# Hybrid layer (gated DeltaNet, RWKV-7, sliding-window attention): series of transposes in twos behind a half tile

**Profile.** How to read it: one execution, slowest core, us unless ns; L and a number is a source line. 1 busy time by engine, 2 the same in 40 slices (tenths; PEclk the granted TensorE clock), 3 DMA queues, 4 the chain that set the end, 5 groups by cost and what they waited for, 6 DMA issues and landing times. The chain is left out here.

```text
span 1867.5 us, 28780 instructions
## 1 busy us (share of the span) xinstructions
PE 1818.1 (97%) x11396; PEld 1492.7 (80%) x11396; DVE 1155.1 (62%) x1332; ACT 676.2 (36%) x1146; POOL 603.8 (32%) x429
## 2 busy tenths in 40 slices
PE   8999999999999999899989989999999999999996
PEld 7778888877788888788867768888888888888885
DVE  3756666767419930377768642967566666565576
ACT  3435434335321121265642131243333333444250
POOL 1211222221122332244415482665555554500000
PEclk9999999999999999899999999999999999999998
DMA  6345674235673376377665464134544445488562
GB/s 173 51 105 138 148 183 126 56 85 139 169 189 93 105 163 205 120 217 237 176 211 170 137 206 123 79 102 136 192 146 150 155 158 187 144 287 289 182 223 113
DMA packets 383029, 292.75 MB, mean 157 GB/s; under 512 B 170764, under 2 KB 314764, under 8 KB 380848
## 3 DMA queue, kind: packets, MB, share of 16 engines
q1 hardware_dynamic: 307328, 236.87, 43.1%
q10 hardware_dynamic: 75568, 54.04, 10.2%
HBM read 195.84 MB, written 94.98 MB: 156 GB/s over the span
## 5 line engine op out<-in xcount | busy, mean ns | idle before, releaser
L158 PE MATMUL bank<-xhi,w_hi 128*128 128x512 f32 x976 | 387.8, 397 | 1.8 <-POOL w_lo L446 0.9
L160 PE MATMUL bank<-xhi,w_lo 128*128 128x512 f32 x976 | 380.7, 390 | 0.0
L159 PE MATMUL bank<-xlo,w_hi 128*128 128x512 f32 x976 | 379.9, 389 | 0.0
L446 POOL TENSOR_TENSOR w_lo<-w_raw,w_hi 128x1024 fp32r<-128x1024 f32 x61 | 167.9, 2753 | 576.5 <-ACT w_hi L813 576.5
L158 PEld LDWEIGHTS bank<-xhi,w_hi 128*128 128x128 f32 x976 | 183.3, 188 | 41.8 <-issue 4.0
L160 PEld LDWEIGHTS bank<-xhi,w_lo 128*128 128x128 f32 x976 | 183.2, 188 | 39.3
L159 PEld LDWEIGHTS bank<-xlo,w_hi 128*128 128x128 f32 x976 | 183.4, 188 | 38.4 <-issue 1.8
L1924 POOL TENSOR_TENSOR ff_ring_lo<-ff_w_sums,ff_ring_hi 128x512 fp32r<-128x512 f32 x88 | 125.7, 1429 | 73.7 <-ACT ff_ring_hi L2202 73.4
L1924 POOL TENSOR_TENSOR ff_ring_lo<-ff_raw,ff_ring_hi 128x512 fp32r<-128x512 f32 x66 | 97.2, 1474 | 152.6 <-ACT ff_ring_hi L2202 152.5
L799 ACT ACTIVATE work<-bank 128x512 f32<-128x512 f32 x70 | 41.9, 599 | 259.7 <-PE bank L160 251.4
L165 PE MATMUL b_ps<-x1hi,ff_ring_hi 128*128 128x512 f32 x264 | 103.1, 391 | 0.7 <-POOL ff_ring_lo L1924 0.7
(11 more groups left out here) (405 smaller groups left out, 4024.2 us busy)
## 6 DMA issues: line engine op xcount, KB each, us to landing
w_raw<-in_w_in ACTq DMA_DIRECT2D x61, 512.0 KB, 4.4
hid_ops<-y SPq DMA_DIRECT2D x77, 256.0 KB, 2.8
ff_raw<-hid_ops SPq DMA_DIRECT2D x77, 256.0 KB, 4.0
op<-opnd SPq DMA_DIRECT2D x16, 1152.0 KB, 5.5
u<-work ACTq DMA_DIRECT2D x68, 256.0 KB, 4.1
b_gate<-u SPq DMA_DIRECT2D x24, 512.0 KB, 3.6
ff_raw<-in_ffn_gate SPq DMA_DIRECT2D x22, 512.0 KB, 4.1
ff_raw<-in_ffn_up SPq DMA_DIRECT2D x22, 512.0 KB, 6.0
```

The source lines that it names most:

```text
L158: pe.matmul(out, w_hi, x_hi, start=first, stop=False)
L159: pe.matmul(out, w_hi, x_lo, start=False, stop=False)
L160: return pe.matmul(out, w_lo, x_hi, start=False, stop=last)
L446: pool.tensor_tensor(w_lo[b][:, :, :], w_raw[b][:, :, :], as_f32(w_hi[b][:, :, :]), ALU.subtract).then_inc(w_lo_done, 1)
```

**Old kernel.**

| | before |
|---|---|
| median of 3 runs | 1869.78 us (1869.3 to 1874.88) |
| profiled execution | 1869.28 us, span 1867.5 us |
| TensorE busy | 1818.1 us, 97% |
| VectorE busy | 1155.1 us, 62% |
| ScalarE busy | 676.2 us, 36% |
| GpSimd busy | 603.8 us, 32% |
| granted clock of TensorE | 0.991 |
| start of one half-tile product to the next | 0.23 us |
| TensorE's waits from 130 to 300 us | none listed |

**Reference program.**

```python
u = x @ w_in[l]                                  # (1024 x 1024) @ (1024 x 7688)
ua, ub, uc, ug = _split(u, GROUP_COLS)
oa = _gdn_branch(ua, ...)      # conv, silu, l2norm, chunked delta rule: needs k and v token-major too
ob, v_first = _rwkv7_branch(ub, x, ...)   # token shift, decay, kk, a, k: needs v, a, k token-major too
oc = _swa_branch(uc, swa_sinks[l])
merged = gates[:, :, 0] * (oa @ w_branch_a) + gates[:, :, 1] * (ob @ w_branch_b) + gates[:, :, 2] * (oc @ w_branch_c)
x = _layer_norm(ALPHA * x + merged @ w_out[l], ln1_w[l], ln1_b[l])
hid = silu(x @ ffn_gate[l]) * (x @ ffn_up[l])
x = _layer_norm(ALPHA * x + hid @ ffn_down[l], ln2_w[l], ln2_b[l])
```

**Patch.** The list ITEMS is laid out otherwise: two series may stand behind one half tile before the next half tile is taken. The RWKV series now stand two each behind q = 18 to 20, 24 to 26, 29 to 31 and 35 to 37, the DeltaNet ones behind 59, 60, 65, 66, 72, 73, 75 and 76. Every series keeps its place in the order of series; no operation is added or taken away. All waits that are worked out from the list (done_at, turn_slot, turned_by) follow it.

```diff
         for one in todo:
-            at = max(at + 1, first)
-            turn_after[at] = one
+            at = max(at, first)
+            at += len(turn_after.get(at, ())) == 2
+            turn_after.setdefault(at, []).append(one)
     ITEMS = []
     for q in range(NQ):
         ITEMS.append(q)
-        if q in turn_after:
-            ITEMS.append(turn_after[q])
+        ITEMS += turn_after.get(q, [])
```

**After the run.** The kernel now needs 1.5% more time.

The changed kernel took 1897.5 us (median of 4, 1894.74 to 1900.88), against 1869.54 us for the kernel before beside it: 28 us more, ratio 1.0146, 95% interval 1.0131 to 1.0161. The forecast was 1893 us. The profiled execution took 1900.88 us, with a span of 1899.1 us.

A forecast was written before the change was run, and what follows sets the result against it. TensorE, 97% busy and without waits between 130 and 300 us, was taken to bound the stage, so new waits add directly. Losses of 14 + 6 + 1 + 3 = 24 us gave 1893 us, range 1882 to 1903.

The forecast's parts named there:

- Three stalls behind a held-up copy: Behind q = 19, 24, 30 TensorE waits for ScalarE's late copies: 4.5 to 4.7 us each, 14 us in all.
- Stores in the last group: Last RWKV group: fourth series copied only after store wait, sixth needs that copy near 280 us: about 6 us more.
- Net cost of pairing: All 20 pairs: ScalarE's copy outlasts the second series by about 0.3 us per pair, against a small saving; +3 us net.
- The third group's operands: Third RWKV group: waiting for its operands, now one half tile earlier, adds perhaps 1 us.
- The way to the other side: VectorE's result for L854 comes earlier, preparation running ahead of delayed products; waits vanish, near 1867 us; faster given 0.03.

**Why the forecast held, and where its sum was off.**

The change made the kernel 28 us slower (ratio 1.0146, interval 1.0131 to 1.0161), 1897.5 us where 1893 was forecast. The main cause: behind two series, a half tile gets the bank of the half tile just before it, since only three banks go round. TensorE, which had no wait from 130 to 300 us, therefore waits for a copy that ScalarE makes late, first because ScalarE waits for VectorE ahead of it, then because it waits for the stores of the series. With the copy made first and, in the last two RWKV groups, the series stored first, the kernel took 1869.74 us with its series still in twos, against 1868.2 us for the kernel before: ratio 1.0009, so 26 of the 28 us are gone. Counted in the traces, those two edits took away 21.4 of the 28.1 us lost in the four RWKV groups. Of the 6.7 us left, 5.6 lie in the second group, whose stores were not moved, and the DeltaNet groups win back 2.8 with either kernel.

That 24 us were forecast and some 25 found in the traces is in part luck: a term that was missing (half-speed products behind the stalls, some 7 us in the first three groups) was nearly cancelled by one of the wrong sign (3 us lost against 2.8 won).

**Three stalls behind a held-up copy: right in place, 14 us of 20 in size.** The forecast had 4.5 to 4.7 us at each of q = 19, 24 and 30, in all 14 us, read off the distance between the start of the next half tile and the end of the copy. The idle times came to 4.32, 4.23 and 4.23 us (12.8 in all). But the three groups lost 7.1, 6.8 and 6.0 us, 19.9 in all (by the starts of ScalarE's copies of the half tiles around each group, in the traces before and after, less the series by which the lists differ there). The forecast left out that TensorE's granted clock falls to half around such an idle time and stays there for some us after TensorE has started again: behind the first stall the products start 0.43 us apart from 147.2 to 152.3 us, 0.23 us before and after. With 18 products put into each of the three idle times the waits ended as before, the clock stayed at 1.00, and the kernel took 8.8 us less by the ratios (6.7 us in the three groups of its trace). So a stall of 4.3 us cost 6 to 7.

**Stores in the last group: right in kind, 2 us small.** The forecast had 6 us, as the fourth series would be copied only after a store wait while six series came within three half tiles. The trace has 5.6 us of TensorE's waits for copies of series there, half-clock products behind them, and 8.2 us lost in the group. The stores were late because SyncE issues the large stores and the masked blocks first: the v tiles, copied by 282.6 us, were sent from 293.62 us. With the half tile copied first and those series stored first the last group lost nothing; with the copy first alone it lost 9.5 us.

**One hold-up behind the other: missed.** The forecast put stores into the last group alone. With only ScalarE's copy moved ahead, the kernel took 1885.96 us, where taking away the three groups' loss would have given some 1876 (1868.2 times 1.0146, less 19.9): the second group still lost 6.5 us and the third 4.1, now because the series waited for their stores. In the changed kernel the held-up copy hides that limit.

**Net cost of pairing: wrong in sign.** The forecast added 3 us: 0.3 us per pair for an idle ScalarE's copy that a second series wouldn't cover, less a small saving. The second series does cover it: the half tile starts 0.85 us after a pair, against 0.35 to 0.41 us after one series, with no wait in the DeltaNet groups. There is next to no saving either, as each series still costs 0.50 us: up to q = 75 the DeltaNet groups won 0.4 us. And they got faster in all: with twos in them alone the kernel took 1865.23 us against 1868.2 us, ratio 0.9979 (0.9967 to 0.9991). By the traces 2.5 of the 2.9 us won there are TensorE's one wait of 2.40 us for VectorE, which vanished. In the kernel before, a product of VectorE that started 0.21 us after a step of GpSimd took 3.31 us; with the twos it started 0.67 us ahead of that step and took 1.23. The forecast had no such term, and no run isolated it.

**The third group's operands: nothing.** The forecast allowed 1 us because that group's first series moved from q = 30 to q = 29, one half tile earlier. The traces have no such wait, and there was none to expect: in the kernel before, VectorE had these operands complete at 210.1 us, and TensorE came to the place behind q = 29 only at 212.7 us. In the changed kernel the two times are 229.2 and 230.9 us.

**The way to the other side** (preparation running ahead of a delayed TensorE, so that the waits dissolve) did not happen: ScalarE's waits for VectorE stayed at 6.08, 6.81 and 5.13 us against 6.14, 5.18 and 5.18, because VectorE's own step comes 3 us behind a mask (L999) whose products TensorE issues right behind that same half tile: at q = 19 of the trace before VectorE stood 6.62 us until they were done.

The terms in numbers: forecast 14 + 6 + 1 + 3 = 24 us; found in the traces 19.9 + 8.2 + 0 - 2.8 = 25.3 us, and 28 us by the times of the whole kernel. The 2.7 us between the two have no cause that a run shows. What the late stores cost by themselves stays open, as no run moved them and left the copy late.

**What to carry to other kernels.**

With a ring of n banks, list for each item whose copy it waits for, and compare it with what the copying engine does between: moving small work next to a big item can turn the slack of a whole item into that of a few small ones, without one operation added. Such a stall is then to be priced with the half-speed stretch behind it (here 4.3 us of idling cost 6 to 7 us), and after one limit is lifted the next one on the same chain (here the stores of a two-tile ring) has to be read before a gain is promised. And a small gain that comes with a new order is to be looked up before it is credited to the idea: the DeltaNet half of this change gained 3 to 4 us by itself, most of it because one step of VectorE no longer met one of GpSimd.

**What the runs showed of the hardware.**

The granted clock fell from 1.00 to 0.50 (2.4 to 1.2 GHz) in or just behind each of the three stalls of 4.2 to 4.3 us between dense work. Behind the first two, the products ran at half speed from the start and for 5.0 us or so (from 147.2 to 152.3, and from 191.75 to 196.8 us). Behind the third, the first three still ran at full speed and the half-speed ones came from 244.6 to 248.0 us. The length of a single idle time didn't settle it: one of 2.40 us in the kernel before (until 507.66 us) left the clock at 1.00, and one of 2.71 us in the changed kernel (until 40.47 us) was followed by 0.50.

The Trainium skill, page "TensorE: Matmul & The Clock Gate", section "What's actually happening", says that this is neither frequency scaling nor a boost: half speed is the state of rest, and activity releases it. The trace agrees, since extra products whose result nobody reads kept the clock at 1.00 through all three places. The same page, section "Back-to-back issue gap", gives about 216 ns for the isolated gap from one 512-column product to the next at full clock, and about 427 ns at half by its formula; here, each with its own weight load, they are 0.23 us and 0.43 us apart, which is near these. For a sustained stream of weight loads and products the section gives about 131 ns per 512-column product at full clock; the traces don't bear that out for the float32 products here, and the measured 0.23 us decides.

A VectorE product of 128x1024 float32 elements took 3.31 us where a GpSimd step of that size had started 0.21 us before it, and 1.23 us where it started 0.67 us ahead of that step, which then took 2.81 us in place of 2.43.
